# Expert loop: down products of the block before between the gate and the up products

**Profiler page.** The page is one execution under the profiler, slowest core; times in us unless marked ns, Lnnn a source line. Parts: engine busy times, 40 slices in busy tenths (PEclk is TensorE's granted clock), DMA queues, the critical chain, the costliest instruction groups (busy, mean ns, idle before and its releaser), DMA issues.

```text
span 1556.6 us, 26915 instructions
## 1 busy us (share of the span) xinstructions
PE 1464.2 (94%) x9518; PEld 1267.7 (81%) x9519; DVE 908.9 (58%) x1816; ACT 565.6 (36%) x929; POOL 507.9 (33%) x319
## 2 busy tenths in 40 slices
PE   4899999999999999999999999999999999999980
PEld 3787777888887877789989988898889999999980
DVE  6627853222225547955657777776777656666656
ACT  3426652211114012333343444344434333333434
POOL 2981150000000330224435545555555322222220
PEclk9999999999999999999999999999999999999995
DMA  8230011111115133698999999999999999999976
GB/s 297 96 108 28 15 35 41 55 41 54 47 48 216 29 142 144 235 295 257 270 281 299 320 327 310 305 313 327 316 303 316 358 365 380 373 375 376 372 243 229
DMA packets 113100, 347.95 MB, mean 224 GB/s; under 512 B 10001, under 2 KB 49455, under 8 KB 96647
## 3 DMA queue, kind: packets, MB, share of 16 engines
q1 hardware_dynamic: 87847, 261.50, 44.3%
q0 software_dynamic: 25184, 85.51, 22.1%
HBM read 286.94 MB, written 59.51 MB: 223 GB/s over the span
## 4 chain that ended last, share of the span: by engine, by line
PE 81%; DVE 8%; DMA 6%; ACT 2%; issue 2%; POOL 0%; SPq 0%; DVEq 0%; POOLq 0%; ACTq 0%
PE bank L1033 30%; PE bank L766 21%; PE bank L1074 10%; PE bank L922 5%; PE bank L1070 4%; DMA W<-in_w_exp_up_dram 4%; PE bank L1018 3%; PE bank L808 3%; DMA xg<-x_rows,gidx 1%; PE bank L1013 1%; ACT S_sb L1175 1%; DVE S_sb L1486 1%; DMA acc_rows<-ysb,sidx 1%; DVE small L1489 1%; PE bank L981 1%
## 5 line engine op out<-in xcount | busy, mean ns | idle before, releaser
L1033 PE MATMUL bank<-xgT,W 128*128 128x148 f32 (+2 forms) x4096 | 514.3, 286 | 3.8 <-DMA W<-in_w_exp_up_dram 2.4
L1033 PEld LDWEIGHTS bank<-xgT,W 128*128 128x128 f32 x4096 | 502.2, 191 | 4.4 <-issue 4.2
L705 POOL DMA_INDIRECT acc_rows<-ysb,sidx x100 | 203.6, 2036 | 456.5 <-DVE ysb L1820 203.9
L766 PE MATMUL bank<-XT,u_hi 128*128 128x512 f32 x768 | 238.5, 392 | 6.9 <-DVE XT L1427 4.2
L1855 DVE TENSOR_TENSOR wd_lo<-W,wd_hi 128x2048 fp32r<-128x2048 f32 x64 | 145.4, 2272 | 54.5 <-ACT wd_hi L1329 54.5
L766 PEld LDWEIGHTS bank<-XT,u_hi 128*128 128x128 f32 x768 | 144.3, 189 | 37.8 <-DVE XT L1427 4.9
L1422 DVE TENSOR_TENSOR u_lo<-u_raw,u_hi 128x1024 fp32r<-128x1024 f32 x38 | 56.4, 1490 | 166.1 <-ACT u_hi L1138 166.0
L677 POOL DMA_INDIRECT xg<-x_rows,gidx x77 | 120.0, 1559 | 101.6 <-DVE gidx L1712 73.0
L1329 ACT ACTIVATE wd_hi<-W 128x2048 fp32r<-128x2048 f32 x64 | 122.3, 1910 | 83.3 <-DMA W<-in_w_exp_down_dram 81.0
L766 PE MATMUL bank<-XT,u_lo 128*128 128x512 f32 x384 | 150.0, 391 | 0.0
L1332 ACT ACTIVATE sig<-bank 128x296 f32<-128x296 f32 (+2 forms) x64 | 26.1, 407 | 282.2 <-PE bank L1033 282.2
(11 more groups left out here) (307 smaller groups left out, 2337.5 us busy)
## 6 DMA issues: line engine op xcount, KB each, us to landing
W<-in_w_exp_gate_dram SPq DMA_DIRECT2D x64, 1024.0 KB, 7.8
W<-in_w_exp_up_dram SPq DMA_DIRECT2D x64, 1024.0 KB, 10.5
W<-in_w_exp_down_dram SPq DMA_DIRECT2D x64, 1024.0 KB, 13.7
u_raw<-in_w_in_dram SPq DMA_DIRECT2D x26, 512.0 KB, 4.1
xin<-in_x_dram SPq DMA_DIRECT2D x8, 512.0 KB, 3.7
x_part<-in_x_dram SPq DMA_DIRECT2D x8, 512.0 KB, 9.7
x_rows<-x_part POOLq DMA_DIRECT2D x8, 512.0 KB, 3.2
xh<-x_rows SPq DMA_DIRECT2D x8, 512.0 KB, 12.8
```

Source lines behind the costliest of these rows:

```text
L705: gp.indirect_dma_start(out=acc_dram[:, :], out_offset=bass.IndirectOffsetOnAxis(ap=sidx[j][0:size, c:c + 1], axis=0), in_=ysb[j % 2][0:si ...
L766: last = mm(out, (hi, lo)[a][:, cols_of(k)], rhs_of(k, b), start=i + q == 0, stop=i == len(chunks) - 1 and q == 2)
L1033: last = mm(bank[3 + q][:, f * SLOTS:f * SLOTS + slots], W[j][:, q * 2048 + c * FF + f * P:q * 2048 + c * FF + (f + 1) * P], xgT[j][:, c, ...
```

**Starting point.**

- time, median of 3 runs: 1557.65 us (1557.38 to 1561.02)
- the profiled execution's own time: 1558.34 us
- span of the profiled execution: 1556.6 us
- PE busy: 1464.2 us, 94% of the span
- DVE busy: 908.9 us, 58%
- ACT busy: 565.6 us, 36%
- POOL busy: 507.9 us, 33%
- DMA: 347.95 MB, mean 224 GB/s
- chain that ended last: PE 81%, DVE 8%, DMA 6%, ACT 2%, issue 2%

**Reference program.**

```python
def _swiglu(x, wg, wu, wd):
    return jnp.dot(jax.nn.silu(jnp.dot(x, wg)) * jnp.dot(x, wu), wd)

def expert_block(acc, blk):
    tok_b, gate_b, e = blk
    xb = x_pad[tok_b]
    yb = _swiglu(xb, w_eg[e], w_eu[e], w_ed[e]) * gate_b[:, None].astype(xb.dtype)
    return acc.at[tok_b].add(yb), None
```

**Patch.** TensorE's order within a block becomes: list, gate products, transposes, down products of the block before, up products. The wait for `h_ready_full` moves from before the gate products to before the up products, and the gate products wait for a new semaphore `gate_taken` instead (bank 3 free). `gu_ready` now counts the gate and the up half by themselves: ScalarE's sigmoid waits for the gate half alone; the weight loads wait for the up half, as before. ScalarE and VectorE take the down results (`take_y`) before they work on `h_full`, `h_hi` and `h_lo` of the block, and no longer after. The amount of work is the same.

```diff
             def load_expert(it, j, e):
                 w = W[j]
-                sp.wait_ge(gu_ready, it * 2 + (j + 1))
+                sp.wait_ge(gu_ready, it * 4 + 2 * (j + 1))
...
-            def gate_up(j, slots, with_tables):
-                for q in range(2):
-                    if q and with_tables:
-                        pe.wait_ge(diag_ready, 1)
-                        mm(bank[7][:, 2 * P:4 * P], ones[:, :], diag[:, :, :].rearrange("p a b -> p (a b)"), start=True, stop=True).then_inc(rows_of_table, 1)
-                    for f in range(NF):
-                        for c in range(ND):
-                            last = mm(bank[3 + q][:, f * SLOTS:f * SLOTS + slots],
-                                      W[j][:, q * 2048 + c * FF + f * P:q * 2048 + c * FF + (f + 1) * P],
-                                      xgT[j][:, c, 0:slots], start=c == 0, stop=c == ND - 1)
+            def gate_up(j, q, slots):
+                for f in range(NF):
+                    for c in range(ND):
+                        last = mm(bank[3 + q][:, f * SLOTS:f * SLOTS + slots],
+                                  W[j][:, q * 2048 + c * FF + f * P:q * 2048 + c * FF + (f + 1) * P],
+                                  xgT[j][:, c, 0:slots], start=c == 0, stop=c == ND - 1)
                 last.then_inc(gu_ready, 1)
+
+            def table_rows():
+                pe.wait_ge(diag_ready, 1)
+                mm(bank[7][:, 2 * P:4 * P], ones[:, :], diag[:, :, :].rearrange("p a b -> p (a b)"), start=True, stop=True).then_inc(rows_of_table, 1)
...
-                    wait(pe, h_ready_full, it * 4 + j)
-                    gate_up(j % 2, slots, isinstance(it, int) and it == 0 and j == 0)
+                    wait(pe, gate_taken, it * 4 + j)
+                    gate_up(j % 2, 0, slots)
+                    if isinstance(it, int) and it == 0 and j == 0:
+                        table_rows()
...
                     transposes((j + 1) % 2, rows_of)
                     behind(down, it, j, slots, slots_before)
+                    wait(pe, h_ready_full, it * 4 + j)
+                    gate_up(j % 2, 1, slots)
...
-                    wait(act, gu_ready, it * 4 + (j + 1))
+                    wait(act, gu_ready, it * 8 + 2 * j + 1)
                     wait(act, h_ready_full, it * 4 + j)
                     A(sig[:, :, 0:slots], ...ACT.Sigmoid).then_inc(sig_ready, 1)
...
                     take_transposes(1 - r, form(j, 2, slots, slots_before))
+                    behind(take_y, it, j, slots, slots_before)
                     wait(act, h_ready_full, it * 4 + (j + 1))
...
                     A(h_hi[r][:, :, 0:slots], h_full[:, :, 0:slots], ACT.Copy).then_inc(h_hi_ready, 1)
-                    behind(take_y, it, j, slots, slots_before)
...
-            STEPS = 8
+            STEPS = 7
...
-                        wait(dve, gu_ready, it * 4 + j)
+                        wait(dve, gu_ready, it * 8 + 2 * j)
...
-                    chain(v.tensor_tensor(sig[:, :, 0:slots], sig[:, :, 0:slots], bank[3]..., ALU.mult), 7)
+                    v.tensor_tensor(sig[:, :, 0:slots], sig[:, :, 0:slots], bank[3]..., ALU.mult).then_inc(gate_taken, 1)
+                    behind(take_y, it, j, slots, slots_before)
+                    wait(dve, gate_taken, it * 4 + (j + 1))
+                    wait(dve, gu_ready, it * 8 + 2 * (j + 1))
                     wait(dve, h_ready, it * 8 + 2 * j)
                     v.tensor_tensor(h_full[:, :, 0:slots], sig[:, :, 0:slots], bank[4]..., ALU.mult).then_inc(h_ready_full, 1)
...
-                    behind(take_y, it, j, slots, slots_before)
```

More of the change, by code:

```diff
@@ L316, in build @@
         gu_ready = sem("gu_ready")
+        gate_taken = sem("gate_taken")
         sig_ready = sem("sig_ready")
@@ L1857, in quad @@
                     wait(dve, sig_ready, it * 4 + (j + 1))
-                    chain(v.tensor_tensor(sig[:, :, 0:slots], sig[:, :, 0:slots], bank[3][:, 0:NF * SLOTS].rearrange("p (f s) -> p f s", f=NF)[:, :, 0:slots], ALU.mult), 7)
+                    v.tensor_tensor(sig[:, :, 0:slots], sig[:, :, 0:slots], bank[3][:, 0:NF * SLOTS].rearrange("p (f s) -> p f s", f=NF)[:, :, 0:slots], ALU.mult).then_inc(gate_taken, 1)
+                    behind(take_y, it, j, slots, slots_before)
+                    wait(dve, gate_taken, it * 4 + (j + 1))
+                    wait(dve, gu_ready, it * 8 + 2 * (j + 1))
                     wait(dve, h_ready, it * 8 + 2 * j)
```

**After the run.** Change in run time: +0.86%.

The changed kernel took 1574.1 us (median of 5 runs, 1566.12 to 1578.24), the kernel before 1558.31 us beside it: a ratio of 1.0086, 95% interval 1.0072 to 1.0100. It is slower, by about 13 us by this ratio and about 16 us at the medians. Its single times spread over 12 us, those of the kernel before over 5 us. The profiled execution took 1578.24 us, the slowest of the five, with a span of 1576.5 us against 1556.6 us, so its profile shows the loss at its largest.

A forecast was written before the change was run, and what follows sets the result against it. The prediction took TensorE to bound the expert loop, with the DMA engines full as well; 6 (weights) + 3.6 (start) - 2 (end) gave about +8 us, so 1566 us, range 1559 to 1580.

The forecast's parts named there:

- TensorE bounds the loop, and a full block keeps its period: Expert loop: TensorE busy 149.45 of 150 us at full clock, so a full block keeps its period of 11.08 us.
- The weights' window shrinks from 14.9 to 11.4 us, and short blocks must wait: Short blocks: less time from freed buffer to gate products, up half lands 14.0 us after issue; +6 us, +3 to +15.
- one loss of 3.5 us of lead, plus some bubbles: Short blocks: the weight loads lose 3.5 us of lead mostly once, plus some bubbles; estimate +6 us.
- The +6 us of the forecast: Estimate for the short blocks' wait for weights, from +3 to +15 us.
- the DMA queue never being empty: Weight loads: the DMA queue still never empties, so the loss is mostly one of 3.5 us of lead.
- The start: +3.6 us predicted: Second block: up products come behind the gather, +4.6 us, less about 1 us as weight loads begin later and compete less.
- The end: -2 us predicted: Last block: the scatter before the last leaves 3.6 us earlier, against about 2 us of VectorE and ScalarE work laid bare.
- The gather rarely adds: Gather latency of 10.7 us against about 11.6 us between indices and transposes, so it should rarely add time.
- The strongest way to the other side: DMA queue keeps its rate, short blocks lose almost nothing, earlier scatters and shorter tail outweigh the start: about 1555 us.

**Why the prediction was right on the side and short on the size.**

The measured outcome, 1574.1 us against 1558.31 us, has two causes of about equal weight. The first is that the gate products wait for both halves of weights whose buffer is now freed only one block before: with that wait split in two and nothing else touched, the kernel took 1565.0 us. The second is the start, where the up products of the second block now stand behind a wait for a gather: with the up products of that one block put ahead of the wait, and nothing else touched, the kernel took 1564.3 us. With both edits it took 1558.1 us, the time of the kernel before. So beside that kernel the wait for the weights alone costs 6.2 us and the start alone 6.9 us, and beside the changed kernel either edit wins 9 to 10 us at the medians, 6 to 8 us by the ratios to the kernel before; whether the losses do more than add is open within 3 us.

The changed kernel was profiled twice. The first profile is of an execution of 1578.24 us, the slowest of its group; the second of one of 1569.62 us. Stages are measured between the starts of the lists of rows, each block's first matmuls.

**TensorE bounds the loop, and a full block keeps its period.** Right. In the short blocks the period stays at about 11.1 us wherever no weights are waited for (every fourth is about 11.5 us, with the wait split as well), and the long and middle blocks together grew by only 1.3 of 494 us. What these 1.3 us are was not looked into; they stay with both edits.

**The weights' window shrinks from 14.9 to 11.4 us, and short blocks must wait.** Right in kind: with a window of 11.4 us TensorE waited 15 times for the up half in the first profile, 11.3 us in all, and 5 times, 4.5 us, in the second, against 4 times, 2.4 us, in the kernel before. The wait is not one loss of 3.5 us of lead, plus some bubbles, as I had pictured it; it recurs through the stage. The short blocks lost 12.5 us in the first profile and 5.2 us in the second, and the kernel with only this loss took 6.2 us more than the one with neither. The +6 us of the forecast lies near the lower of these by luck, since the picture behind it was another. Two blocks of the first profile, by the chain (start us, us, what), and the same place in the kernel with the wait split:

```profile
1394.91 3.24 PE bank L1030 x29
1398.14 0.88 PE bank L1019 x8
1399.02 2.77 PE bank L1075 x12
1401.79 3.58 PE bank L1030 x32
...
1405.97 10.87 DMA W<-in_w_exp_up_dram
...
1417.07 3.81 PE bank L1030 x32
```

```profile
1416.29 0.19 PE bank L1015 x8
1416.48 3.67 PE bank L1031 x32
```

The up products end, the buffer is free, the load is issued at 1405.97 us, and the gate products that need it start at 1417.07 us, 11.1 us later, with one whole block in between. With the wait split the gate products follow their list at once (1416.29, 1416.48). Such waits recur up to the end of the stage. I had leaned on the DMA queue never being empty. Between the first and the last short block the DMA engines moved 356 GB/s (1217 to 1521 us) against 370 in the kernel before (1207 to 1500 us) and 370 with the wait split, while their busy share hardly differed (1.02, 1.03, 1.03). The bytes were the same, 108 MB, so the lower rate is the longer stage seen from the other side and no cause of its own; a full queue and a busy share near 1 did not show that a load came in time. Every wait also delays the end of its block and so the freeing of the next buffer; whether the waits prolong one another by this was not isolated.

**Where the scatters stand.** The kernel before with its loads held back by 3.6 us has the same window in the old order of work, and took 1.0033 times the kernel before (1.0017 to 1.0049). The new order with the short window, the start mended, took 1.0035 times (1.0024 to 1.0047). So the short window costs about 5 us in either order. The 12.5 us of the first profile are more than that. In that profile 21 scatters of the short blocks wait for the scatter before; in the second profile, which lost 5.2 us, only 2 do. That this makes the wait for the weights longer is read from two profiles of one kernel and not isolated by a run, and with the wait split the same stringing of scatters costs nothing. The Trainium skill, "DMA: Bandwidth & Descriptors", section "Queues, rings and completion order", says that each DMA engine takes turns packet by packet between the queues that have work for it. By that rule a load shares the engines with any gather or scatter in flight. No run here isolates this; what the traces show is that the same load landed 14.0 us after its issue in the short blocks of the kernel before, at 376 GB/s, and after 9.5 us in its longer blocks (850 to 1150 us), at 313 GB/s.

**The start: +3.6 us predicted, +5.0 and +5.2 measured in the two profiles.** The forecast was +4.6 us for the up products that now stand behind the gather, less 1 us for a gather that competes with fewer loads. The mechanism was right; one term was off and one left out. The gather landed 21.1 us after the first list (685.29 + 9.67 - 673.88) and not 23.3 us (694.10 - 670.84) as before, so -2.2 us where I had put -1. The up products behind it cost 4.56 us, as predicted. Left out was the clock: after 4 us in which TensorE was nearly idle the granted clock fell, as the windows view of the changed kernel shows (the third column from the right is the granted clock, and the busy time of TensorE is the first number behind the 4.00):

```profile
691.00:695.00 4.00, 0.61 (x5) 0.36 (x3) 4.00 (x2) 0.45 (x1) 2.77 (x2) 1.00 0.96 306
695.00:699.00 4.00, 3.90 (x20) 3.23 (x21) 0.91 (x2) 1.42 (x3) 0.00 (x0) 0.60 0.97 382
699.00:703.00 4.00, 4.00 (x12) 3.07 (x11) 0.75 (x1) 0.01 (x1) 0.00 (x0) 0.54 0.12 45
703.00:707.00 4.00, 4.00 (x26) 3.59 (x25) 1.49 (x2) 2.05 (x3) 0.00 (x0) 1.00 0.00 0
```

TensorE was busy for 0.61 of 4 us and ran the next 8 us at 0.60 and 0.54, near the lower level of 1.2 GHz. The first twelve down products behind the gather took 5.33 us in the changed kernel's chain (from 697.54 us) and 2.96 us in that of the kernel before:

```profile
696.36 2.96 PE bank L1074 x12
```

That is 2.4 us for a wait of 3.5. The three terms give -2.2 + 4.6 + 2.4 = +4.8 us of the 5.0. With the up products put ahead of the wait, the clock stayed at 1.00 (694 to 698 us) and these first two blocks took 28.8 us, 1.4 us less than in the kernel before. The Trainium skill, "TensorE: Matmul & The Clock Gate", Part 1, names two states of the array's clock, 1.2 GHz when idle and 2.4 GHz when busy; these rows agree.

**The end: -2 us predicted, -2.0 and -2.3 measured.** From the last list to the end the kernel went from 57.1 to 55.1 us. The last two scatters, first in the kernel before (last list at 1499.47 us), then in the changed one (1521.43 us), from GpSimd's timeline (the bracket is the idle time before and what ended it):

```profile
1512.22 1.59 POOL L705 DMA_INDIRECT acc_rows<-ysb,sidx  x1 [8.04 <-ACT ysb L1315]
1519.03 1.57 POOL L705 DMA_INDIRECT acc_rows<-ysb,sidx  x1 [5.23 <-DMA acc_rows<-ysb,sidx]
```

```profile
1531.92 1.59 POOL L706 DMA_INDIRECT acc_rows<-ysb,sidx  x1 [5.25 <-DVE ysb L1819]
1539.01 1.57 POOL L706 DMA_INDIRECT acc_rows<-ysb,sidx  x1 [5.50 <-ACT ysb L1320]
```

The last but one left 10.5 us after the last list and not 12.8 us, so 2.3 us earlier where I had put 3.6. The last one then waited no longer for it but for its own rows, and left after 17.6 us and not 19.6 us. The mechanism was right; the 2 us came from a smaller lead than I had put in.

**The gather rarely adds.** Right for the short blocks, where TensorE waited for no gather. The gather at the start is the exception told above.

**The strongest way to the other side,** short blocks that lose almost nothing and a shorter tail, 1555 us, did not come about. Even with both waits mended the kernel took 1558.1 us, no less than the kernel before.

Summed by stages, the first profile gives 5.0 + 12.5 + 1.3 - 2.0 = +16.8 us for the change, where +8 was forecast; the second gives 5.2 + 5.2 + 1.2 - 2.3 = +9.3 us. The medians of the times lie between, at +15 to +16. The forecast fell short at both losses: at the start by the clock, in the short blocks by waits that come back.

**What to carry to other kernels.**

When products are moved to the end of a block, look at two things that move with them: the buffer that their end frees, and the wait at their head that was sized for the old place. One semaphore for two loads makes the earlier consumer wait for the later load; give each half its own, and the slack of the order is kept (here it won 6 to 9 us). And in a fill stage, put work that does not need the gather ahead of the wait for it, not behind it: here an idle TensorE cost the wait of 3.5 us and then 2.4 us more at about half the clock.

**What the runs showed that I had not expected.**

One kernel, one input, two patterns: the short blocks of the changed kernel took 310.1 us when its scatters went out on their own and 317.4 us when most waited for the one before, and its times ranged from 1566 to 1580 us. The patterns are not shown to be the cause of that whole spread. The mean granted clock goes with the times as well: the fastest of the 11 executions, 1566.12 us, had 0.985 and the slowest, 1580.32 us, 0.978, and those of the kernel before went from 1555.82 us at 0.985 to 1562.82 us at 0.979. The relation is loose, though: 0.982 stands beside 1566.95, 1574.1 and 1578.24 us. Where in the other executions the clock was lower is open, as they left no trace. A wait of 3.5 us cost TensorE another 2.4 us by the granted clock (0.60 and 0.54 over the 8 us behind it). And a load that waits for nothing else can land later and cost less: the up half landed 12.6 us after its issue with the wait split and 11.3 us in the changed kernel, which is 9 us slower at the medians.
